# Mixer output and query projection in two passes over token groups, with the residual step inside the other group's pass

## What was changed

The 520 tokens are divided into two groups: group 0 holds tokens 256 to 519 (264 columns, the 8 sample tokens among them), group 1 tokens 0 to 255. The output projection becomes two passes over its weights, one for each group, and so does the query projection. Group 0's residual step is written in pieces, one chunk at about two of three slabs, between the weight splits of group 1's output pass, and group 1's between those of group 0's query pass. Each pass fetches and splits all weights of its projection. The squares of the projection move from GpSimd to ScalarE; GpSimd still adds them up. The transposes of x stand after the last 17 slabs of the first pass.

```diff
+        GROUP = [slice(SEQ // 2, T), slice(0, SEQ // 2)]
+        GN = [T - SEQ // 2, SEQ // 2]
...
-        g_out = Gemm("out", plain(i["w_out"], 2, 0), DB // 2, 2, SL, NC, x_high, x_low)
-        g_q = Gemm("q", plain(i["xa_wq"], 2, 0), DB // 2, 2, SL, NC, x_high, x_low)
+        g_out = [Gemm(f"out{g}", plain(i["w_out"], 2, 0), DB // 2, 2, SL, NC, x_high, x_low, tokens=GROUP[g]) for g in range(2)]
+        g_q = [Gemm(f"q{g}", plain(i["xa_wq"], 2, 0), DB // 2, 2, SL, NC, q_high[g], q_low[g], tokens=slice(0, GN[g])) for g in range(2)]
...
-        SPLIT_AT = {9: 2, 13: 3}
-        assert SPLIT + len(SPLIT_AT) == SL
+        SLABS = DB * SL
+        TURN0 = SLABS - XT
+
+        def piece(p, p0):
+
+            c = (2 * (p - p0) + 2) // 3
+            return c if p >= p0 and p0 + 3 * c // 2 == p and c <= NC else None
...
+            def add_post(g, j):
+
+                k = g * DB + j
+                pool.wait_ge(sem("post_squared"), k + 1)
+                if j == 0:
+                    if g:
+                        pool.wait_ge(sem("post_summed"), g)
+                    pool.tensor_copy(post_acc[:, :, 0:GN[g]], post_sq[:, :, 0:GN[g]]).then_inc(sem("post_added"), 1)
+                else:
+                    pool.wait_ge(sem("post_added"), k)
+                    pool.tensor_tensor(post_acc[:, :, 0:GN[g]], post_acc[:, :, 0:GN[g]], post_sq[:, :, 0:GN[g]], ALU.add).then_inc(sem("post_added"), 1)
...
+            for j in range(DB):
+                add_post(0, j)
+            for p in range(SLABS):
+                c = piece(p, 4)
+                if c is not None and c % 2:
+                    add_new(0, c - 1)
+                if p % SL == SL - 1:
+                    add_post(1, p // SL)
+            for j in range(DB):
+                add_new(1, 2 * j)
...
+            def take_branch(g, j):
+                b = acc_ready(g_out[g], 0, j)
+                acc = ps[:, b:b + 2, 0:GN[g]]
+                if g * DB + j:
+                    act.wait_ge(sem("post_added"), g * DB + j)
+                act.activation(post_sq[:, :, 0:GN[g]], acc, ACT.Square).then_inc(sem("post_squared"), 1)
+                act.activation(branch[g][:, 2 * j:2 * j + 2], acc, ACT.Copy).then_inc(sem("acc_taken"), 1)
...
+            def new_high(g, c):
+                w = NORM["norm_xa_pre"] + c
+                act.wait_ge(sem("x_new"), g * NC + c + 1)
+                act.activation(q_high[g][:, c], xt[:, c, GROUP[g]], ACT.Copy, scale=par[:, w:w + 1]).then_inc(sem("norm_high"), 1)
+                if g * NC + c >= 2:
+                    act.wait_ge(sem("new_added"), (g * NC + c) // 2)
+                act.activation(new_sq[:, c % 2, 0:GN[g]], xt[:, c, GROUP[g]], ACT.Square).then_inc(sem("new_squared"), 1)
+
+            for p in range(SLABS):
+                split_high(g_out[0], 0, p + SPLIT)
+                if p > TURN0:
+                    x_turn_taken(p - TURN0 - 1)
+                if p % SL == SL - 1:
+                    take_branch(0, p // SL)
+            for p in range(SLABS):
+                split_high(g_out[1], 0, p + SPLIT)
+                if p == 0:
+                    x_turn_taken(XT - 1)
+                if p == 2:
+                    post_root(0)
+                c = piece(p, 4)
+                if c is not None and c < NC:
+                    new_high(0, c)
+                if p % SL == SL - 1:
+                    take_branch(1, p // SL)
+            for p in range(SLABS):
+                split_high(g_q[0], 0, p + SPLIT)
+                if p == 1:
+                    new_root(0)
+                if p == 3:
+                    post_root(1)
+                c = piece(p, 5)
+                if c is not None and c < NC:
+                    new_high(1, c)
+            for p in range(SLABS):
+                split_high(g_q[1], 0, p + SPLIT)
+                if p == 1:
+                    new_root(1)
...
+            def weigh(g, c):
+                w = NORM["norm_mix_post"] + c
+                dve.scalar_tensor_tensor(branch[g][:, c], branch[g][:, c], par[:, w:w + 1], ssum[:, GROUP[g]],
+                                         ALU.mult, ALU.mult).then_inc(sem("post"), 1)
+
+            def new_chunk(g, c):
+
+                if c == 0:
+                    weigh(g, 0)
+                if c + 1 < NC:
+                    weigh(g, c + 1)
+                if c < NC:
+                    dve.wait_ge(sem("post"), g * NC + c + 1)
+                    dve.tensor_tensor(xt[:, c, GROUP[g]], xt[:, c, GROUP[g]], branch[g][:, c], ALU.add).then_inc(sem("x_new"), 1)
+                if c:
+                    w = NORM["norm_xa_pre"] + c - 1
+                    dve.wait_ge(sem("norm_high"), g * NC + c)
+                    dve.scalar_tensor_tensor(q_low[g][:, c - 1], xt[:, c - 1, GROUP[g]], par[:, w:w + 1],
+                                             q_high[g][:, c - 1].bitcast(F32), ALU.mult, ALU.subtract).then_inc(sem("norm_low"), 1)
...
+            for p in range(SLABS):
+                split_low(g_out[0], 0, p + SPLIT)
+            for p in range(SLABS):
+                split_low(g_out[1], 0, p + SPLIT)
+                if p == 2:
+                    post_mean(0)
+                if p == 3:
+                    post_rstd(0)
+                    dve.wait_ge(*after("x_turns_taken", XT))
+                c = piece(p, 4)
+                if c is not None:
+                    new_chunk(0, c)
+            for p in range(SLABS):
+                split_low(g_q[0], 0, p + SPLIT)
+                if p == 1:
+                    new_mean(0)
+                if p == 2:
+                    new_rstd(0)
+                if p == 3:
+                    post_mean(1)
+                if p == 4:
+                    post_rstd(1)
+                if p % SL == SL - 1:
+                    scale_q(0, p // SL)
+                c = piece(p, 5)
+                if c is not None:
+                    new_chunk(1, c)
...
+            def slab(g, p, ready=None):
+
+                c0 = p % SL * KS
+                if p % SL == 0:
+                    pe.wait_ge(sem("acc_taken"), g.block(0, p // SL) - 1)
+                if ready is not None:
+                    pe.wait_ge(*ready)
+                slot, b = (g.slab0 + p) % SPLIT, g.acc(p // SL) * 4
+                pe.wait_ge(sem("w_low_ready"), g.slab(0, p) + 1)
+                for k in range(KS):
+                    for m in range(2):
+                        for n, (w, x) in enumerate(((w_high, g.high), (w_high, g.low), (w_low, g.high))):
+                            ins = pe.matmul(ps[:, b + m, 0:g.tokens.stop - g.tokens.start], w[:, slot, k, m * P:(m + 1) * P], x[:, c0 + k, g.tokens],
+                                            start=c0 + k == 0 and n == 0, stop=c0 + k == NC - 1 and n == 2)
+                ins.then_inc(sem("slab_used"), 1)
+
+            for p in range(SLABS):
+                slab(g_out[0], p, ready=(sem("mixed_low"), p + 1) if p < SL else None)
+                if p >= TURN0:
+                    x_turn(p - TURN0)
+            for p in range(SLABS):
+                slab(g_out[1], p)
+                if p == 1:
+                    pe.wait_ge(sem("post_added"), DB)
+                    group_summed(post_acc, 3, 0, "post_summed")
+            for p in range(SLABS):
+                slab(g_q[0], p, ready=(sem("norm_low"), NC) if p == 0 else None)
+                if p == 0:
+                    pe.wait_ge(sem("new_added"), NC // 2)
+                    group_summed(new_acc, 7, 0, "new_summed")
+                if p == 2:
+                    pe.wait_ge(sem("post_added"), 2 * DB)
+                    group_summed(post_acc, 3, 1, "post_summed")
+            for p in range(SLABS):
+                slab(g_q[1], p, ready=(sem("norm_low"), 2 * NC) if p == 0 else None)
+                if p == 0:
+                    pe.wait_ge(sem("new_added"), NC)
+                    group_summed(new_acc, 7, 1, "new_summed")
```

More of the change, by code:

```diff
@@ L19, with __init__ @@
 class Gemm:
-    def __init__(self, name, sources, iters, blocks, slabs, chunks, high, low, memory=False):
+    def __init__(self, name, sources, iters, blocks, slabs, chunks, high, low, memory=False, tokens=None):
+        self.tokens = tokens
         self.name, self.sources, self.iters, self.blocks, self.slabs = name, sources, iters, blocks, slabs
@@ L147, in build @@
         XH, XL, H0, H1, M0, W0 = (arena0 + k * CH for k in range(6))
+        GROUP = [slice(SEQ // 2, T), slice(0, SEQ // 2)]
+        GN = [T - SEQ // 2, SEQ // 2]
+        M1 = M0 + 2 * NC * GN[0] * 4 - CH
+        W0 = M1 + CH
         SLAB = KS * COLS * 4
@@ L265, in build @@
         assert top[0] <= XL + CH
-        branch = at("branch", [P, NC, T], F32, M0)
+        group_at = [M1, M1 + NC * GN[0] * 4]
+        branch = [at(f"branch{g}", [P, NC, GN[g]], F32, group_at[g]) for g in range(2)]
         top[0] = CONV
@@ L271, in build @@
         xsum = more("xsum", [P, T])
+        post_sq = more("post_sq", [P, 2, GN[0]])
         assert top[0] <= arena0
```

(170 more changed lines are left out.)

7 lines of the change are left out of this document (3 added, 4 removed).

## The computation

```python
def rmsnorm(x, w):
    y = x32 * lax.rsqrt(jnp.mean(x32 * x32, axis=-1, keepdims=True) + EPS)
    return (y * w.astype(F32)).astype(x.dtype)
...
    mixed = jnp.concatenate([lru_out, o.reshape(B, L, GDN_V_WIDTH).astype(xn.dtype)], axis=-1)
    return mixed @ p['w_out'], lru_conv, lru_h, gdn_conv, S.astype(xn.dtype)
...
def cross_attn(xn, mk, mv, p):
    q = (xn @ p['xa_wq']).reshape(B, L, XA_HEADS, XA_HEAD_DIM)
...
    x = x + rmsnorm(m, p['norm_mix_post'])
    c = cross_attn(rmsnorm(x, p['norm_xa_pre']), mk, mv, p)
    x = x + rmsnorm(c, p['norm_xa_post'])
```

## Where the time went without the edit

| what | before |
|---|---|
| time, median of 3 (lowest to highest) | 3485.13 us (3484.43 to 3487.37) |
| the profiled execution's own time | 3488.08 us |
| span of the profile | 3486.5 us |
| TensorE busy | 3246.6 us (93%) |
| VectorE busy | 1862.6 us (53%) |
| ScalarE busy | 1205.8 us (35%) |
| GpSimd busy | 276.8 us (8%) |
| read from HBM | 357.93 MB |

### One profiled run, no edit

One profiled execution on the slowest core, in us unless ns is written; L12 is line 12 of the kernel. 1 busy time (PEld: TensorE's weight loads), 2 busy tenths in 40 slices (PEclk: granted clock), 3 DMA queues, 4 the chain that ended last, 5 costly groups with the idle time before them and its releaser, 6 DMA issues.

```text
span 3486.5 us, 61098 instructions
## 1 busy us (share of the span) xinstructions
PE 3246.6 (93%) x24666; PEld 3071.2 (88%) x24666; DVE 1862.6 (53%) x2523; ACT 1205.8 (35%) x1716; POOL 276.8 (8%) x294
## 2 busy tenths in 40 slices
PE   7999999998798999798799679999999999999996
PEld 5789999996588899697279669999999999999996
DVE  4544244426766622724412588888888886322324
ACT  5433233226111223312112355555555554321222
POOL 0000000001312022300111100000000000000002
PEclk9999999998798899899899889999999999999998
DMA  7552333322200223325742334333333334432323
GB/s 262 168 178 85 91 94 93 91 62 63 73 1 0 85 91 109 122 91 183 271 144 90 103 107 122 117 117 118 118 113 120 120 113 144 142 110 90 103 91 116
DMA packets 400603, 393.02 MB, mean 113 GB/s; under 512 B 20427, under 2 KB 362716, under 8 KB 392879
## 3 DMA queue, kind: packets, MB, share of 16 engines
q1 hardware_dynamic: 386010, 311.51, 29.0%
q0 software_dynamic: 11920, 69.55, 5.5%
q10 hardware_dynamic: 2576, 10.62, 0.9%
HBM read 357.93 MB, written 33.95 MB: 112 GB/s over the span
## 4 chain that ended last, share of the span: by engine, by line
PE 62%; DVE 7%; ACT 2%; issue 1%; DMA 1%; ACTq 0%; DVEq 0%; POOL 0%; POOLq 0%
PE ps L2089 15%; PE ps L2466 14%; PE ps L2435 8%; PE ps L2437 8%; PE ps L2436 8%; PE ps L2229 2%; PE ps L2400 2%; PE ps L2238 1%; PE ps L2244 1%; DMA cache<-in_cache_mem_k 1%; DVE cache L1789 1%; DVE branch L1727 0%; DVE x_low L1732 0%; DMA h_in<-h_mid 0%; DVE x_last L2021 0%
## 5 line engine op out<-in xcount | busy, mean ns | idle before, releaser
L1384 DVE TENSOR_TENSOR w_low<-w_raw,w_high 128x1024 fp32r<-128x1024 f32 x260 | 319.4, 1230 | 838.1 <-ACT w_high L874 837.9
L2435 PE MATMUL ps<-set_high,w_hi 128*128 128x260 f32 x2464 | 700.6, 284 | 27.7 <-DVE set_low L1901 22.0
L2437 PE MATMUL ps<-set_high,w_lo 128*128 128x260 f32 x2464 | 700.0, 284 | 0.0
L2436 PE MATMUL ps<-set_low,w_hi 128*128 128x260 f32 x2464 | 700.0, 284 | 0.0
L2089 PE MATMUL ps<-x_high,w_high 128*128 128x260 f32 x3104 | 628.7, 284 | 32.7 <-DVE x_low L1732 24.4
L2089 PE MATMUL ps<-x_low,w_high 128*128 128x260 f32 x3104 | 626.4, 283 | 0.0
L2089 PE MATMUL ps<-x_high,w_low 128*128 128x260 f32 x3104 | 625.1, 283 | 0.0
L874 ACT ACTIVATE w_high<-w_raw 128x1024 fp32r<-128x1024 f32 x260 | 275.2, 1060 | 769.6 <-PE ps L2089 644.0
L2089 PEld LDWEIGHTS ps<-x_high,w_high 128*128 128x128 f32 x3104 | 479.5, 190 | 37.7 <-issue 21.9
L2435 PEld LDWEIGHTS ps<-set_high,w_hi 128*128 128x128 f32 x2464 | 467.9, 190 | 31.7 <-DVE set_low L1901 25.3
L2089 PEld LDWEIGHTS ps<-x_low,w_high 128*128 128x128 f32 x3104 | 482.3, 190 | 0.0
(11 more groups left out here) (435 smaller groups left out, 4184.1 us busy)
## 6 DMA issues: line engine op xcount, KB each, us to landing
w_raw<-in_w_in SPq DMA_DIRECT2D x96, 512.0 KB
raw<-in_ffn_w_up SPq DMA_DIRECT2D x176, 256.0 KB, 2.9
raw<-in_ffn_w_gate SPq DMA_DIRECT2D x176, 256.0 KB, 3.2
raw<-in_ffn_w_down SPq DMA_DIRECT2D x176, 256.0 KB, 3.0
w_raw<-in_xa_wk SPq DMA_DIRECT2D x32, 512.0 KB
w_raw<-in_xa_wv SPq DMA_DIRECT2D x32, 512.0 KB
w_raw<-in_w_out SPq DMA_DIRECT2D x32, 512.0 KB
w_raw<-in_xa_wq SPq DMA_DIRECT2D x32, 512.0 KB
```

The source lines that it names most:

```text
L1384: dve.tensor_tensor(w_low[:, slot], w_raw[:, (g.slab0 + jj) % RAW], w_high[:, slot].bitcast(F32), ALU.subtract).then_inc(sem("w_low_ready" ...
L2435: pe.matmul(ps[:, bank, 0:HALF], high, set_high[:, kp, x], start=kp == 0, stop=False)
L2436: pe.matmul(ps[:, bank, 0:HALF], high, set_low[:, kp, x], start=False, stop=False)
L2437: ins = pe.matmul(ps[:, bank, 0:HALF], low, set_high[:, kp, x], start=False, stop=kp == KP - 1)
```

## On the chip

Run time stayed within half a per cent, up by 0.47%.

The changed kernel takes 3500.04 us (median) against 3484.73 us for the kernel before in the same comparison: 1.0047 of its time, 95% interval 1.0036 to 1.0059, so it is about 0.5% slower. One disturbed execution of each kernel is left out of that ratio. The profiled execution took 3500.09 us, its span is 3498.5 us, 12.0 us more than before.

A forecast was written before the change was run, and what follows sets the result against it. TensorE was taken to bound the kernel only in parts. Of 38.7 us removable, about 16 us for residual pieces and 4 for roots and reciprocals are lost, about 18 gained: 3,468 us, range 3,454 to 3,483.

The forecast's parts named there:

- The idle gap of the residual step: In the two windows after the mixer output's pass, 38.7 us lost to waiting and a lowered clock could be removed.
- TensorE's own work: Matmul count and columns stay as they are, and the transposes stay on TensorE.
- the two-slot handoff without pieces: Refilling a split slot takes ScalarE and VectorE 2.33 us, barely fitting in the 2.89 us TensorE spends per slab.
- The strongest way to a slower kernel: Two-slot handoff fails in every slab: 0.4 us over 128 slabs, 51 us, giving 3,498 us; any slower kernel had 0.09.
- the residual pieces: Between weight splits, pieces no longer fit: 0.6 to 1.3 us lost per three slabs, about 16 us over 16 groups.
- roots and reciprocals: The four roots and reciprocals were put at 4 us lost.
- the length of a slab with a piece: Split, VectorE's weighing and adding, then ScalarE's scaling and squaring take about 3.9 us before ScalarE may split again.
- the slab without a piece: The free slab among three was put at 1.1 us, making 8.9 us with two piece slabs, against 8.67.
- The stretching of VectorE by GpSimd: Beside residual pieces, GpSimd's sums of squares stretch a VectorE operation from 0.75 to 1.80 us.
- I expect that to hold: Weight fetching doubles to about 220 GB/s, twice the 111 of a share of 0.34, and was expected to hold.

## Review

### Why the prediction was wrong

The forecast was 3,468 us, in a range of 3,454 to 3,483, and a faster kernel. The kernel takes 3500.04 us and is slower.

**Main cause.** The idle gap of the residual step did go, 38.7 us of it, but passes of half the tokens leave TensorE only 2.89 us of work on a slab where it had 5.78, and two things do not fit behind that. ScalarE and VectorE wait for each other inside every residual piece: with ScalarE's part moved one piece later the changed kernel took 3479.60 us, 20.4 less. And GpSimd's large transfers hold up the weights: with the same bytes spread out it took 3484.78 us, 15.3 less. With both edits it took 3464.54 us, 35.5 less, and even then 8.4 us are lost at the start of the first output pass. Together that is more than the gap.

A loss here is the time of a pass beyond 120.3 ns for each of TensorE's instructions, the rate of the output pass before; the passes are cut one or two slabs late, at the small matmuls that sum the squares. The four passes of the changed kernel lose 53.6 us; the forecast's sum had 20. The two with residual pieces (group 1's output, group 0's queries) lose 27.7, where the forecast had the 20; group 1's query pass loses 15.4 and group 0's output pass 10.5, where it had nothing. These three differences make 33.6 us, and the forecast was 32 too low.

**Right: the gap and TensorE's own work.** The 38.7 us were put as what the change can remove. TensorE's waits for the residual step's low parts, 24.4 us before, are absent after, and the passes follow on each other: where group 1's output pass meets group 0's query pass, TensorE is busy 19.20 of 19.20 us. With both costs taken away the kernel took 3464.54 us, 20 less than before.

**Right: the two-slot handoff without pieces.** It was said that the 2.33 us in which ScalarE and VectorE refill a split slot barely fit in TensorE's 2.89. In the first pass, beside the transposes and away from large transfers, 758 matmuls and transposes took 91.20 us, 120.3 ns each, the same as before. The strongest way to a slower kernel was named as this handoff failing in every slab, with 3,498 us. That it failed in every slab is not what happened, and that the figure lies close to the measured time is chance.

**Wrong in size: the residual pieces.** They were put at 0.6 to 1.3 us for three slabs, about 16 us over 16 groups of three, and 4 more for roots and reciprocals, 20 together. The two passes with pieces lose 15.3 (group 1's output) and 12.4 us (group 0's queries), 27.7 together. The mechanism and the length of a slab with a piece, in which VectorE and then ScalarE take their turns, were right (3.9 us forecast, 3.79 in the trace). The sum over three slabs was short: by ScalarE's splits three slabs took 9.95 us on average in the query pass and 10.47 in the output pass, 1.28 and 1.80 over TensorE's 8.67, which makes 24.6 us over the 16 groups. One term that was short is the slab without a piece, put at 1.1 us: in a stretch of the trace it took 1.86, 0.81 of it a wait of ScalarE for TensorE to free the slot. The estimate also left out that in group 1's output pass ScalarE squares and copies the output every fourth slab; that this makes 15.3 out of 12.4 is argued, not tried. The stretching of VectorE by GpSimd, which the estimate leaned on, does not decide: it is still there in the run with ScalarE's part a piece later, and the two passes then lose 7.2.

**Wrong: "I expect that to hold" of the doubled fetch.** This is the step that failed outright: late weight slabs stood at nothing in the sum, and spreading the large transfers out gave back 15.3 us. The step compared averages, about 220 GB/s wanted with a share of the data movers' time at 111 GB/s, and on average it does hold: with the transfers spread out the last pass ran at 224 GB/s without a wait of TensorE for a slab. But fetched slabs lie in four buffers until they are split, so the fetch is four slabs ahead: 4 x 5.78 = 23.1 us of work before, 4 x 2.89 = 11.6 after. The read of x (4 MB) took about as long before as after (the last number is us to landing):

```profile
x_rows<-in_x_prompt POOLq DMA_DIRECT2D x1, 4096.0 KB, 15.2
```

```profile
x_rows<-in_x_prompt POOLq DMA_DIRECT2D x1, 4096.0 KB, 14.9
```

Before, it lay inside the 23.1 us and TensorE did not wait for a slab; after, a weight slab beside it came in after 14.0 us and TensorE waited 1.88. At the start of the last pass the keys (2 MB) and the copy of x (4.2 MB) were issued within 1 us and two caches (1 MB each) 22 us later, where before the keys went 61 us ahead of the copy. A slab there took 20.6 us, TensorE stood 10.4, and the pass lost 15.4.

**Not priced: the start.** 10.5 us are lost in group 0's output pass. Spreading the read of x gave back 2.4. With slabs of half the work the first two are used up before ScalarE, which waits for the mixer's last low part, has split the third: TensorE stands 3.69 us, and the 26 matmuls behind that wait lose 2.7 more at a granted clock of 0.50. This is read from the trace and was not tried.

### What to carry to other kernels

Halving the work per weight slab halves every cover that was measured in slabs: look for each transfer and each wait that was shorter than the old cover and is longer than the new one, and compare it with the slots ahead, not with average bandwidth. When small work is placed between the steps of a pipeline on two engines, write it so that neither waits for what the other makes in the same step; take the result of the step before. A gap that is filled is worth only what the filling does not take from the steady state.

### What was not expected of the hardware

A few MB on GpSimd's queue slow a stream of 512 KB slabs on the other queue far below an even share: from 1520 to 1546 us the weights got 2.51 of 9.00 MB, 97 GB/s, while all the data movers together moved 346. The wait that followed also cost clock. After standing 10.41 us, TensorE's first 14 matmuls came 0.21 us apart instead of 0.12, the lower of its two levels (1.2 against 2.4 GHz), and the granted clock was 0.75 in the 6.1 us from there; that is 14 x 0.09, about 1.3 us on top of the wait.

```profile
1545.97 0.58 PE L2410 MATMUL ps<-q_high,w_high 128*128 128x256 f32 x1 [10.41 <-DVE w_low L1453]
```
